# Scan of the pairs: where the weight pieces of the next projection stand within a step

### Which function is being tuned?

```python
def _rwkv_scan(r, decay, k, v, a_vec, b_vec, s0, reverse, emit):
    def step(s, inp):
        w_t, k_t, v_t, a_t, b_t = inp[:5]
        sa = jnp.einsum("bhvk,bhk->bhv", s, a_t)
        s = s * w_t[:, :, None, :] + sa[..., None] * b_t[:, :, None, :] + v_t[..., None] * k_t[:, :, None, :]
        y = jnp.einsum("bhvk,bhk->bhv", s, inp[5]) if emit else None
        return s, y
    ...
```

### What does the change do?

In steps 0 to 6 of seven pairs, the piece that stood behind the products of the solved values is put behind the products of the state, as the second one there. Step 7, the last pair and the sum of the pieces stay.

```diff
-        FILL = ((2, 1, 1),) * 7 + ((2, 2, 0),)
+        FILL = ((2, 0, 2),) * 7 + ((2, 2, 0),)
         FILL_LAST = ((1, 1, 0),) * 8
```

### Where does the old version spend its time?

One profiled execution on the slowest core, in us unless ns is written; L12 is line 12 of the kernel. 1 busy time (PEld: TensorE's weight loads), 2 busy tenths in 40 slices (PEclk: granted clock), 3 DMA queues, 4 the chain that ended last, 5 costly groups with the idle time before them and its releaser, 6 DMA issues.

```text
span 2364.0 us, 60642 instructions
## 1 busy us (share of the span) xinstructions
PE 2300.6 (97%) x23652; PEld 1978.3 (84%) x23652; DVE 1227.5 (52%) x2425; ACT 1169.3 (49%) x1967; POOL 1342.0 (57%) x566
## 2 busy tenths in 40 slices
PE   6999999999999999999999999999999999999997
PEld 3787787778877888899999888888888888888886
DVE  2488778777873433455655454554444533333322
ACT  3244545454553434544444555555555555555554
POOL 1013223222332344468888878787877877787786
PEclk9999999999999999999999999999999999999999
DMA  9922112111211233257677545544555555555553
GB/s 390 378 85 72 41 59 68 64 41 59 68 64 50 81 98 107 98 192 259 238 247 253 178 169 178 175 171 163 181 173 169 179 175 177 171 172 173 171 183 133
DMA packets 101243, 360.68 MB, mean 153 GB/s; under 512 B 11184, under 2 KB 14768, under 8 KB 101072
## 3 DMA queue, kind: packets, MB, share of 16 engines
q1 hardware_dynamic: 99872, 356.89, 43.8%
q10 hardware_dynamic: 1200, 1.25, 0.2%
HBM read 356.00 MB, written 2.10 MB: 151 GB/s over the span
## 4 chain that ended last, share of the span: by engine, by line
PE 89%; DVE 2%; ACT 2%; issue 1%; DVEq 0%; ACTq 0%
PE ps L223 27%; PE ps L224 14%; PE ps L196 6%; PE ps L198 6%; PE ps L197 6%; PE ps L684 5%; PE ps L686 4%; PE ps L685 4%; PE ps L837 2%; PE ps L815 1%; PE ps L800 1%; PE ps L970 1%; PE ps L941 1%; PE ps L842 1%; PE ps L959 1%
## 5 line engine op out<-in xcount | busy, mean ns | idle before, releaser
L187 POOL TENSOR_TENSOR wlo<-raw,whi 128x1024 fp32r<-128x1024 f32 x555 | 1336.6, 2422 | 968.5 <-ACT whi L178 920.1
L223 PE MATMUL ps<-acts,whi 128*128 128x512 f32 x2560 | 907.4, 399 | 1.3 <-DVE acts L2748 1.3
L178 ACT ACTIVATE whi<-raw 128x1024 fp32r<-128x1024 f32 x562 | 591.7, 1054 | 287.5 <-PE ps L198 140.1
L224 PE MATMUL ps<-acts,wlo 128*128 128x256 f32 x2560 | 712.2, 278 | 0.0
L223 PEld LDWEIGHTS ps<-acts,whi 128*128 128x128 f32 x2560 | 480.5, 188 | 111.7 <-DVE acts L2748 1.6
L224 PEld LDWEIGHTS ps<-acts,wlo 128*128 128x128 f32 x2560 | 481.7, 188 | 0.9
L196 PE MATMUL ps<-acts,whi 128*128 128x256 f32 (+1 forms) x1088 | 328.5, 302 | 0.0
L198 PE MATMUL ps<-acts,wlo 128*128 128x256 f32 (+1 forms) x1088 | 325.1, 299 | 0.0
L197 PE MATMUL ps<-acts,whi 128*128 128x256 f32 (+1 forms) x1088 | 325.0, 299 | 0.0
L684 PE MATMUL ps<-acts,whi 128*128 128x512 f32 (+1 forms) x560 | 216.4, 387 | 1.6 <-DVE W L1545 0.9
L196 PEld LDWEIGHTS ps<-acts,whi 128*128 128x128 f32 x1088 | 208.4, 192 | 8.3 <-POOL wlo L187 1.5
(11 more groups left out here) (384 smaller groups left out, 3171.6 us busy)
## 6 DMA issues: line engine op xcount, KB each, us to landing
raw<-stream SPq DMA_DIRECT2D x564, 512.0 KB, 3.3
W<-stream SPq DMA_DIRECT2D x64, 512.0 KB, 9.4
graw<-stream SPq DMA_DIRECT2D x32, 512.0 KB, 4.7
W<-xT SPq DMA_DIRECT2D x4, 1024.0 KB, 8.7
XR<-xT SPq DMA_DIRECT2D x16, 128.0 KB, 5.3
outT<-XR SPq DMA_DIRECT2D x4, 512.0 KB, 3.3
cns<-consts SPq DMA_DIRECT2D x1, 928.0 KB, 11.3
cns<-consts SPq DMA_DIRECT2D x1, 896.0 KB, 7.5
```

What stands on the lines that cost most here:

```text
L178: nc.scalar.activation(high, raw[slot], ACT.Copy).then_inc(hi_done, 1)
L187: nc.gpsimd.tensor_tensor(wlo[slot], raw[slot], whi[slot].bitcast(F32), ALU.subtract).then_inc(lo_done, 1)
L223: nc.tensor.matmul(both_parts, whi[slot][:, k, :], hl[:, :, k0 + k, :], start=first and k == 0, stop=False)
L224: ins = nc.tensor.matmul(ps[:, bank, 0:T], wlo[slot][:, k, :], hl[:, 0, k0 + k, :], start=False, stop=last and k == UK - 1)
```

### How long did it take before?

| | |
|---|---|
| median of 3 runs | 2367.05 us (2366.22 to 2373.0) |
| profiled execution: time, span | 2365.87 us, 2364.0 us |
| PE busy | 2300.6 us, 97% of the span |
| PE weight loads busy | 1978.3 us, 84% |
| DVE, ACT, POOL busy | 1227.5 us, 1169.3 us, 1342.0 us |
| granted TensorE clock | 0.995 |

### Faster or slower?

New time over old: 1.0038, so close to no change.

The changed kernel takes 2378.78 us (median of 12 runs, 2374.42 to 2382.06); twelve runs of the kernel before, beside them, have a median of 2371.36 us (2366.22 to 2373.44). The medians lie 7.4 us apart. The ratio is 1.0038, with a 95% interval of 1.0030 to 1.0045: about 9.0 us slower (0.0038 x 2371.36), with 7.1 to 10.7 us as the bounds. The time lies 0.8 us above the forecast range, which stood on the earlier median of 2367.05 us, and the loss is larger than the forecast 6.5 us.

A forecast was written before the change was run, and what follows sets the result against it. TensorE was taken to bound the scan of the pairs. A loss of 1.1 us a pair, 7.7 us in seven, less up to 1.1 us of covered DVE waits, made about 6.5 us slower: 2373.5 us, range 2366 to 2378 us.

The forecast's parts named there:

- a second piece behind the state: Wait for the state: one piece takes 0.91 us until the next recurrence matmul, two take 1.62 us, so 0.71 us added.
- the solved-values wait, without its piece: From L970 to L990: L990 could start after 0.93 to 0.95 us instead of 1.41 us, saving about 0.46 us.
- step 1: Step 1 of a pair: the second gate product covers the wait, the whole 0.91 us goes and 0.20 us is won.
- in step 3 ACT is late anyway: Step 3 of each of the seven pairs: ACT is late already, so nothing is saved and 0.71 us is lost.
- steps 4 to 6: Steps 4 to 6 of a pair: eight more matmuls in the wait, about even, 0.1 us lost together.
- waits for DVE: TensorE's waits for DVE: the longer block covers up to 1.1 us of them, taken off the 7.7 us loss.
- the longer scan may give time back: Beginning of the inversions: ACT and DVE gain time, short stops shrink, 6.5 us come back, time stays at 2367 us.

### Why the forecast had the cause right and two of its terms wrong

The cause of the loss: the wait for the solved values (from the product L970 to the product L990), which had held one piece, is bounded by ACT's copy, and without the piece that copy stands open. TensorE's idle time there rose from 1.1 to 17.1 us over the kernel, while the wait for the state (from L990 to L959), where the piece went, was covered already. The idle time rose by more than the loss; one reason is that a piece put behind another one needs no joint of its own, 0.20 us. The scans of the seven changed pairs grew by 9.2 us, and the kernel by about 9.0 us (ratio 1.0038, 1.0030 to 1.0045). With ACT's copy done twice in the changed kernel, 0.17 us more, the wait without a piece grew by the whole 0.17 us in six of seven steps; with the same second copy in the kernel before, the piece hid it in all steps but step 3. With the piece put into the wait for the right side, and the state wait left with its one piece, the kernel was still slower (1.0014, 1.0001 to 1.0028; scans 5.0 us longer).

Point by point:

- That a second piece behind the state adds 0.71 us was right. From L990 to L959 the seven steps grew by 0.68 to 0.72 us.
- That the solved-values wait, without its piece, ends 0.93 to 0.95 us after L970, which saves 0.46 us, was right. It ended after 0.93 to 0.94 us and saved 0.46 to 0.48 us in steps 0 and 2.
- That step 1 wins 0.20 us, because the second gate product (the small product `pe_lora_out`) covers its wait, was right: 2.47 us became 1.56 us, and the step won 0.20 us. The joint of a block of pieces, 0.20 us, is saved whole there.
- That in step 3 ACT is late anyway, so that nothing is saved, was right for the step as it stands: L970 to L990 took 1.62 us before and 1.61 us after. But it isn't a loss that can be taken out by itself. With the piece of step 3 alone put back, that step won 0.69 us and step 4 lost 0.39 us, since ACT was then late there; a scan fell by 0.31 us only.
- That steps 4 to 6 come out about even, 0.1 us lost together, was wrong, and it is the largest error in the forecast loss. Step 4 came out even, -0.01 us. Steps 5 and 6 lost 0.21 us each, 0.42 us a pair and 2.9 us in seven. The forecast fits the 1.63 us of step 4 taken for all three; in steps 5 and 6 the same stretch was 1.41 and 1.43 us before, so that emptying it to 0.94 us saved 0.48 us and not 0.69 us. The eight extra matmuls of these steps (the old state with the queries, L975) cost 0.22 us only where they land in the same quarters of the array as the solved-values product. With the rows of the eight crossed, so that they use the other two quarters, L970 to L990 fell to 1.41 us in step 4 and rose to 1.63 and 1.65 us in steps 5 and 6.
- That up to 1.1 us of waits for DVE are covered by the longer block was wrong. The 1.1 us stayed at 1.1 us in three places of 0.36 us, because those places lie in the last pair (at 741.11, 744.69 and 748.27 us in the trace before), which the change doesn't touch. A line of the waits over the whole span was read as if it were the stretch of the change. What came back was about 0.5 us, in two pairs, and no wait for DVE shrank for it. Most of it lies in step 4 of the fourth pair, where the way from L990 to L959 grew by 0.32 us only, from 2.98 to 3.30 us, since a stop of 1.00 us among its products (L998) became one of 0.47 us. The trace names no engine that TensorE waited for there, so this part came by luck.
- That the longer scan may give time back at the beginning of the inversions, named as the way to be not slower, did not come true. Between the scans lie 272.2 us before and 272.4 us after.

With the two terms put right, the sum is 1.39 us in seven pairs, 9.7 us, less those 0.5 us: 9.2 us, what the scans show. A third term, the start, missed too, and it is the larger part of the miss in the time itself: the forecast added its loss to a median of 2367.05 us of three runs, and twelve runs of the same kernel, those three among them, have 2371.36 us, 4.3 us more, as single runs of it reach from 2366.22 to 2373.44 us. The measured 2378.78 us lies 5.3 us above the forecast 2373.5 us. Either error alone would have left the time below 2378 us, the end of the range: 2371.36 and 6.5 us make 2377.9 us, 2367.05 and 9.2 us make 2376.3 us.

### What carries over to other kernels?

In a scan like this one, filler work belongs into every wait that isn't covered yet, one piece each, before a covered wait gets another: what a wait gives back when it is emptied is the filler less the latency that then stands open (in step 0 0.91 us less 0.43 us, the 0.93 us from L970 to L990 less the 0.50 us from L970 to where the piece had started), while a piece in a covered wait costs its whole 0.71 us. Both places tried for the second piece, the state wait and the right-side wait, were covered and made the kernel slower. Measure each step of a loop from start to start before a term is copied from one step to the others, and see where in the span the places of a wait lie before it is counted. A step in which another engine is behind may not be repaired alone: with the piece of step 3 put back, 0.39 of the 0.69 us won were lost again in step 4.

### What did the runs show of the hardware that was not expected?

A stretch with two groups of eight 64x64 matmuls (L970 and L975, then a piece up to L990) took 0.22 us more when both groups used the same two quarters of the array than when they used different ones; in the second case the trace shows them starting in turns 0.02 us apart, in the first the second group starts 0.28 us behind the first. The Trainium skill's page "TensorE: Matmul & The Clock Gate", section "Part 3: Packing small matmuls — row/col tiling", says that matmuls at different tile positions run concurrently in one array; the traces agree, and the 0.22 us are the price where the positions are the same.

A 1024-wide DVE operation with two inputs took 1.21 us with no POOL operation beside it (L1393 in the kernel before). With ACT's copy of the solved values done twice in the kernel before, which made step 3 0.16 us longer, an operation of the same form (L1389, L1387 without the second copy) took 3.40 us in six pairs, where POOL's subtraction, 2.49 us long, had started 0.18 us ahead of it: it ended 1.09 us behind POOL's end, and the state wait behind it was 1.2 us longer in each of the six. In the kernel before, the same two operations start within 0.01 us of each other in five pairs, and there it is POOL's that is longer, 3.45 us in place of 2.37 us (first pair):

```profile
210.98 2.37 POOL L187 TENSOR_TENSOR wlo<-raw,whi 128x1024 fp32r<-128x1024 f32 x1 [7.83 <-ACT whi L178]
...
214.35 3.45 POOL L187 TENSOR_TENSOR wlo<-raw,whi 128x1024 fp32r<-128x1024 f32 x1 [0.99 <-ACT whi L178]
214.36 1.21 DVE L1387 TENSOR_TENSOR W<-W 128x1024 f32<-128x1024 f32 x1
...
219.01 1.21 DVE L1393 TENSOR_TENSOR W<-W 128x1024 f32<-128x1024 f32 x1
```

In the changed kernel L1387 took 3.42 us in all seven pairs, but there it ended about when L990 of step 5 started (217.61 and 217.52 us in the first pair), and the way from L990 to L959 of that step was 2.47 us in every pair, with no stop: such a meeting cost TensorE nothing where DVE was done before the state was due. The page "SBUF — State Buffer" of the Trainium skill, section "Who interferes with whom", says that a DVE instruction with two SBUF inputs contends with a GpSimd instruction that reads SBUF, and that such contention is an exclusive lock; these rows agree with it, though no run here took the POOL operation away.
